# Hybrid decoder trunk: the last score products behind the whole first recurrent projection, the first recurrent taps ahead of the last statistics, two conv buffers swapped

**Profiler page.** The page is one execution under the profiler, slowest core; times in us unless marked ns, Lnnn a source line. Parts: engine busy times, 40 slices in busy tenths (PEclk is TensorE's granted clock), DMA queues, the critical chain, the costliest instruction groups (busy, mean ns, idle before and its releaser), DMA issues.

```text
span 605.5 us, 8753 instructions; the slowest of 8 cores (596.1 to 605.5 us)
## 1 busy us (share of the span) xinstructions
PE 544.6 (90%) x3295; PEld 420.6 (69%) x3295; DVE 410.5 (68%) x704; ACT 329.6 (54%) x528; POOL 270.7 (45%) x217
## 2 busy tenths in 40 slices
PE   3569999999999989979999998999999999998883
PEld 1135778888788867657777766887877878787661
DVE  1797578877888997768989967455546464545323
ACT  3633456664566454656777574365555554554531
POOL 0765342435244549997778826062303121213340
PEclk9779999999999999999999898799999999896995
DMA  8502336643664412231212010315112320131300
GB/s 205 196 0 71 104 107 183 160 125 93 182 198 120 125 45 78 79 113 43 60 44 54 1 42 1 86 53 168 50 43 57 108 51 1 42 140 36 106 0 35
DMA packets 38457, 51.49 MB, mean 85 GB/s; under 512 B 25552, under 2 KB 27024, under 8 KB 38416
## 3 DMA queue, kind: packets, MB, share of 16 engines
q1 hardware_dynamic: 38416, 50.94, 28.9%
HBM read 47.22 MB, written 3.70 MB: 84 GB/s over the span
## 4 chain that ended last, share of the span: by engine, by line
PE 51%; DVE 19%; POOL 12%; ACT 8%; issue 5%; DMA 5%; SPq 1%; ACTq 0%; DVEq 0%; POOLq 0%
PE pp L1458 11%; PE pp L1480 11%; POOL w_lo L581 6%; PE pair L1677 4%; PE pair L1496 4%; PE pair L1797 3%; PE pp L1606 3%; DVE work L1018 3%; PE pair L1813 3%; ACT w_hi L674 2%; PE pair L1560 2%; PE pair L1818 2%; POOL dg_inv L424 2%; POOL zz L420 2%; DVE work L1100 2%
## 5 line engine op out<-in xcount | busy, mean ns | idle before, releaser
L581 POOL TENSOR_TENSOR w_lo<-w_raw,w_hi 128x1024 fp32r<-128x1024 f32 x33 | 80.9, 2452 | 158.3 <-ACT w_hi L674 158.3
L1458 PE MATMUL pp<-hT_hi,w_hi 128*128 128x512 f32 x256 | 106.5, 416 | 7.7 <-DVE hT_lo L1026 3.7
L1458 PE MATMUL pp<-hT_hi,w_lo 128*128 128x512 f32 x256 | 101.7, 397 | 0.0
L1458 PE MATMUL pp<-hT_lo,w_hi 128*128 128x512 f32 x256 | 101.5, 397 | 0.0
L581 POOL TENSOR_TENSOR w_lo<-work,w_hi 128x1024 fp32r<-128x1024 f32 x16 | 38.3, 2392 | 94.7 <-ACT w_hi L674 94.7
L863 ACT ACTIVATE work<-pair 128x128 f32<-128x128 f32 x64 | 17.8, 277 | 97.4 <-PE pair L1813 97.3
L1458 PEld LDWEIGHTS pp<-hT_hi,w_hi 128*128 128x128 f32 x256 | 48.8, 191 | 26.8 <-issue 8.0
L1480 PE MATMUL pp<-hT_hi,w_hi 128*128 128x512 f32 x128 | 56.9, 444 | 2.9 <-DVE work L1082 2.1
L674 ACT ACTIVATE w_hi<-w_raw 128x1024 fp32r<-128x1024 f32 x41 | 43.2, 1054 | 28.5 <-PE pp L1458 14.4
L1458 PEld LDWEIGHTS pp<-hT_lo,w_hi 128*128 128x128 f32 x256 | 49.1, 192 | 11.0 <-issue 1.7
L1480 PE MATMUL pp<-hT_hi,w_lo 128*128 128x512 f32 x128 | 56.4, 441 | 0.0
(11 more groups left out here) (231 smaller groups left out, 1321.2 us busy)
## 6 DMA issues: line engine op xcount, KB each, us to landing
work<-in_w_o SPq DMA_DIRECT2D x11, 512.0 KB, 3.4
grams<-in_xT SPq DMA_DIRECT2D x8, 512.0 KB, 12.3
w_raw<-in_w_k SPq DMA_DIRECT2D x8, 512.0 KB, 3.9
w_raw<-in_w_z SPq DMA_DIRECT2D x8, 512.0 KB, 5.1
work<-in_w_z SPq DMA_DIRECT2D x8, 512.0 KB, 3.4
work<-gc_rows SPq DMA_DIRECT2D x8, 512.0 KB, 6.4
w_raw<-in_w_x SPq DMA_DIRECT2D x8, 512.0 KB, 4.3
w_raw<-in_w_v SPq DMA_DIRECT2D x8, 512.0 KB, 3.8
```

The costliest lines, as they stand in the source:

```text
L581: nc.gpsimd.tensor_tensor(w_lo[buf][:], w_raw[RAWS[unit][0]][:], w_hi[buf][:].bitcast(F32), ALU.subtract).then_inc(lo_split[buf], 1)
L1458: mm = nc.tensor.matmul(dst[:, cols], w[buf][:, d * P:(d + 1) * P], h[:, d, cols], start=(r == 0), stop=(r == PASSES * KT - 1))
```

**Old kernel.**

| | before |
|---|---|
| time, median of 3 runs | 605.78 us (604.87 to 608.24) |
| profiled execution, its time | 607.28 us |
| its span (slowest core; the cores 596.1 to 605.5) | 605.5 us |
| busy: PE / DVE / ACT / POOL | 544.6 / 410.5 / 329.6 / 270.7 us |
| chain that ended last, shares | PE 51%, DVE 19%, POOL 12%, ACT 8% |
| three later taps of a recurrent head (DVE, L1046, 128x1023) | 1,278 ns each |
| first tap of a recurrent head waits (ACT L700 <- DVE kd_w L1127, L1127 being the end of `stats`) | 7.6 us, once |
| PE busy, 212 to 220 us and 268 to 276 us | 5.00 of 8 us, granted clock 1.00; 4.79 of 8 us, granted clock 0.79 |

**Reference program.**

```python
proj = einsum('bsd,de->bse', rmsnorm(x, norm_w), w_in)
# recurrent group
xc = causal_dwconv(lru_x, lru_conv_w) + lru_conv_b          # width 4
r = sigmoid(einsum('bshi,hij->bshj', xh, wa) + ba)
i = sigmoid(einsum('bshi,hij->bshj', xh, wx) + bx)
a = exp(-8 * r * softplus(-lam)); b = sqrt(1 - a*a) * (i * xc)
h_t = a_t * h_(t-1) + b_t
# DeltaNet group, chunks
A = strict_lower((k*beta) @ k.T * decay_mask)               # "grams"
T = I + A                                                   # solved by an inverse
attn = lower(q @ k.T * decay_mask)
```

**Patch.** Four places. The third third of the first recurrent projection is issued ahead of `scores(7)` and not behind it. On ScalarE the first tap of recurrent head 0 comes ahead of the decay exponentials of head 7, without its wait for the statistics. On VectorE the three taps of head 0 come ahead of `stats(7)` and `gram(7)`. And xc[0] and xc[2] change places, so that head 0 is convolved into work[5] and not into work[3], which `stats` still uses; the wait for the statistics goes to head 2, the first in work[3].

```diff
--- before.py
+++ after.py
@@ -288,7 +288,7 @@
         decay = [work[0], work[1]]
         diagonal = work[2]
         q_diagonal = work[3][:, 0:P]
-        xc = [work[3], work[4], work[5]]
+        xc = [work[5], work[4], work[3]]
         lru_r, lru_a, lru_i = work[0], work[1], work[2]
         state, rhs, wsol, o1, o_sum, junk = (work[2][:, i * P:(i + 1) * P] for i in range(6))
         v_conv = work[3]
@@ -752,7 +752,7 @@
                 def lru_tap(l):
                     if l >= 3:
                         act.wait_ge(h_turned, l - 2)
-                    if l == 0:
+                    if l == 2:
                         act.wait_ge(stat_step, STATS * NH)
                     first_tap(conv_x(l), x_unit(l), xc[l % 3][:], pp[l % 2][:], LRU_TAP + (TAPS - 1) * NH + l,
                               LRU_B + l)
@@ -925,10 +925,10 @@
                         lru_square(l - 3)
                     if l >= 2:
                         lru_decay(l - 2)
+                    if l == 1:
+                        decay_exp(NH - 1)
                     if l < 2:
                         high(x_unit(l + 1))
-                    if l == 0:
-                        decay_exp(NH - 1)
                     if l == 4:
                         act.wait_ge(stat_step, STATS * NH)
                         nc.scalar.activation(key_sq[:], key_sq[:], ACT.Sqrt).then_inc(key_root, 1)
@@ -1352,10 +1352,11 @@
                         stats(NH - 2)
                         gram(NH - 2)
                         inverse_rows(NH)
+                    if l >= 1:
+                        lru_taps(l - 1)
+                    if l == 1:
                         stats(NH - 1)
                         gram(NH - 1)
-                    if l >= 1:
-                        lru_taps(l - 1)
                     if l >= 3:
                         lru_gate(l - 3)
                     if l >= 2:
@@ -1716,9 +1717,8 @@
                 for l in range(NH):
                     free = conv_k(NH - 2 + l) if l < 2 else conv_x(l - 2)
                     if l == 0:
-                        big(x_unit(l), pp[l % 2], 0, 2 * third, free)
+                        big(x_unit(l), pp[l % 2], 0, BIG, free)
                         scores(NH - 1)
-                        big(x_unit(l), pp[l % 2], 2 * third, BIG)
                     else:
                         big(x_unit(l), pp[l % 2], 0, GATE_COVER, free)
                         if l >= 2:
```

**Effect.** Change in run time: +0.38%.

| | before | after |
|---|---|---|
| median of 20 runs each | 606.50 us | 609.32 us |
| ratio, after to before, 95% interval | | 1.0038 (1.0022 to 1.0053) |
| profiled execution, its time | 607.28 us | 610.32 us |
| its slowest core; its fastest core | 605.5; 596.1 us | 608.5; 599.1 us |
| busy: PE / DVE / ACT / POOL | 544.6 / 410.5 / 329.6 / 270.7 us | 544.7 / 415.3 / 329.9 / 270.2 us |

The kernel became slower, by 0.0038 x 605.78 = 2.3 us. The runs that the chip disturbed (642 us, 617 us) are in the medians but not in the ratio.

The account below looks back on a forecast made before the run. It took GpSimd's chain to bound the kernel from about 224 us, then TensorE and VectorE in series behind 272 us. GpSimd 2.5 us late, about 0.9 us possibly back, taken as +1.4: 605.8 + 1.4 = 607.2 us, range 604.0 to 609.3.

Parts of the forecast that it names:

- TensorE's wait of 3.00 us before the last scores: TensorE before head 7's scores, waiting for VectorE's grams of head 6: wait removed, second projection ends about 3 us earlier.
- a gain of at most 0.6 us: First gate products on TensorE, started at 236.07: weights come at 235.5 or later, so gates gain at most 0.6 us.
- the stall: VectorE's small SBUF-to-SBUF statistics: held to the end of GpSimd's 2.46 us split at 233.9, grams end near 236.3.
- VectorE's three taps, 3.9 us: VectorE before the last head's weights: three taps of 1.28 us push grams from 230.6 to 234.6, costing GpSimd 0.7 us.
- GpSimd's delay at 2.5 us: GpSimd's clearing of the last grams, 233.91 before: starts 2.5 us late because the grams end near 236.3.
- about 0.9 us, for GpSimd's next weight split: GpSimd's next split, 3.39 us before: meets less VectorE work, so about 0.9 us could come back.
- +1.4 us: Net lengthening taken on the GpSimd chain; behind 272 us TensorE and VectorE run in series with no slack.
- way to slower: GpSimd loses full 2.5 us, TensorE idling before gates and first turn costs 1.6 us in clock: 609.9 us; slower 0.17.

**Why the prediction was right, and where it was not.**

**Main cause.** The kernel got slower, by a ratio of 1.0038 (2.3 us), because GpSimd, which has next to no slack in this stage, waits 2.54 us for the grams of head 7 before it clears them, and then runs the rest of the stage about 2 us late. Three runs show it. With only VectorE's old order put back (statistics and grams ahead of the taps) the ratio was 1.0005 (0.9981 to 1.0030). With everything changed but the clearing moved behind GpSimd's share of the inverse, so that it need not wait, it was 0.9977 (0.9949 to 1.0005). And the kernel before, with 2.3 us of useless memsets on GpSimd at this point and TensorE as it was, came to 1.0035 (1.0011 to 1.0058).

**Point by point.** (Medians of the eight cores are counted from the last statistics product of head 6.)

- The prediction said that TensorE's wait of 3.00 us before the last scores would go and mostly come back before the first gate products. It went; the scores started behind the whole projection at 219.65 us. But the gates, expected at 235.5 us or a little later with a gain of at most 0.6 us, started on core 0 at 236.78, 0.7 us later than the 236.07 of before, and TensorE idled 3.85 us. That step was out by the stall, which the prediction reckoned with only for GpSimd's side: the attention weights were ready at 236.57 and not at 235.5. It was also read from a core that is not typical: in the median of the eight cores the gates started 0.8 us earlier than before (20.08 against 20.84 us) and, being slower, ended 1.0 us later.
- It said that VectorE's three taps, 3.9 us, push back the grams, and that a small product would fall into GpSimd's weight split and be held to its end. Both happened: the product took 2.06 us in place of 0.50 (0.17 where nothing holds it) and ended with the split. With one operand in PSUM the same product took 0.17 us beside the same split. The hold was read from a row of before, an attention step of 1.12 us in place of 0.35, which ended within 0.15 us of a split. The Trainium skill, in SBUF — State Buffer, section "SBUF: two separate sides", says that a VectorE instruction with two SBUF inputs and a GpSimd instruction that reads SBUF take a shared port pair in turn, each for its whole length; by that rule, the trace agrees (2.06 us, to the split's end).
- It put GpSimd's delay at 2.5 us; it was 2.20 us. It then took back about 0.9 us, for GpSimd's next weight split, 3.39 us before, and went on with +1.4 us (2.5 less 0.9 is 1.6; the other 0.2 us has no source). What was to come back is the term that was mis-sized. On core 0, from which it was read, the split did fall to 2.41 us, but the gated input behind it rose from 2.39 to 3.40 us. In the kernel before, VectorE's product (L1153) ran ahead and held up the split; now it waited for the split to end (3.47 us in place of 1.28) and held up the next instruction, as these rows show, the first of the kernel before and the second of the changed one:

```profile
243.63 1.28 DVE L1153 TENSOR_TENSOR pair<-work 128x1024 f32<-128x1024 f32 x1 [0.26 <-ACT work L781]
```

```profile
246.12 3.47 DVE L1153 TENSOR_TENSOR pair<-work 128x1024 f32<-128x1024 f32 x1 [0.44 <-ACT work L781]
```

- The collision moved by one instruction and nothing came back there: the second gated input was 2.31 us late. On six of the eight cores there was no such split to gain from. It took 2.4 us in the kernel before too, and the long instruction was already the gated input, behind a wait of 0.6 us for VectorE (core 3 of the kernel before):

```profile
244.29 2.41 POOL L581 TENSOR_TENSOR w_lo<-w_raw,w_hi 128x1024 fp32r<-128x1024 f32 x1
247.33 3.32 POOL L619 TENSOR_TENSOR work<-work 128x1024 f32<-128x1024 f32 x1 [0.63 <-DVE work L1148]
```

- That wait is the slack that GpSimd had, and it is why a little did come back in the median: GpSimd cleared 2.2 us late, the second scan was 1.9 us late in the first profiled execution and 2.0 us in the second. So 0.2 to 0.3 us came back and not 0.9, by another way, and the fourth scan was 2.2 us late again. The time went by 2.3 us and not by 1.4, closer to the full 2.5 us that the prediction had kept for its way to slower. The forecast of 607.2 us stands against 609.32 us, of which part is the runs' swing: the kernel before was at 606.50 in the same set, and 605.78 x 1.0038 is 608.1 us. A repeat of the changed kernel gave 1.0052 (1.0027 to 1.0078).
- Its way to slower added a fall of TensorE's clock worth 1.6 us. The clock did fall, to 0.62 of full speed between 238 and 242 us, and the first gate products took 4.51 us against 2.74. That fall is not what made the kernel slower: with VectorE's order back the gates took 4.54 us on the same core, and the ratio was 1.0005. Late gates are a second limit close behind the first. When GpSimd was freed of its wait, with gates that ended 0.6 to 1.1 us later still than in the changed kernel, they showed as 0.9 us at the second scan; that was made good again by the fourth, as TensorE's clock then stayed at full speed behind the second scan.

**What stays open.** The stall is shown in the trace, and is 1.68 us of GpSimd's delay; but with the stall removed and the rest as changed the slowest core still gave 1.0042 (1.0022 to 1.0062), while the mean span over the cores fell to 1.07 us over the kernel before, against 2.56 us for the changed kernel. Its share of the measured time is so not settled. When TensorE's order alone was put back, the mean span rose by 5.5 us, of which this stage shows 3.8 us; where the other 1.7 us arose is open too.

**What to carry to other kernels.**

When an engine waits, ask what the work that ends the wait is also needed for: here a wait of TensorE was closed by letting VectorE serve it first, and the order pushed back a result that another engine, with no slack, was about to ask for. Moving work by a few microseconds also changes which instructions of VectorE and GpSimd meet in SBUF; an eight-column product can then cost as much as the 128x1024 instruction beside it. A gain from such a meeting should be taken only if what comes behind it is checked too, since the collision may just move on by one instruction, and only if more than one core shows it.

**What the runs showed of the hardware.**

- VectorE's product with two SBUF operands (128x8) took 2.06 us beside GpSimd's 128x1024 split and 0.17 us with one operand in PSUM. The time it is held is recorded as its busy time, not as idle time: on core 0 this product and the 128x1024 one (L1153, 3.47 us in place of 1.28) add 3.8 us of it with no more work.
- After about 3 us of idle time before the scores, TensorE's clock held on two cores of the kernel before (granted clock 1.00, scores in 2.02 us) and fell on six (0.53 to 0.70, 2.74 to 3.55 us), in one and the same execution. A length of wait read from one core does not say what follows it on the others.
- A kernel that is slower in its timed runs (1.0042) can have a profiled stage as fast as before: its profiled execution was its fastest, 604.66 us against a median of 608.3 us. The mean over eight cores was the steadier measure (standard error 0.2 to 0.3 us with 10 to 12 runs).
